# Prompt attention: work units on three PSUM bank pairs, branch outputs on two banks

## The diff under test

Units go round three pairs of banks (0 to 5) instead of two, so a unit waits for the reader of the unit three back. The branch outputs have banks 6 and 7 instead of 4 to 7, so the first value matmul of a group waits for the copy of the group two back instead of four. ScalarE copies an output bank two exponentials after its group's last one instead of three. The copies in SBUF stay four.

```diff
--- before.py
+++ after.py
@@ -895,6 +895,7 @@
     stored = [sem(f"stored{u}") for u in (0, 1)]
 
     ORDER = (CMP, WIN, SEL)
+    PAIRS = 3
 
     def key_blocks(i):
         return [(CMP, 0)] + [(WIN, b) for b in range(max(0, i - 4), i + 1)] + [(SEL, b) for b in range(i + 1)]
@@ -959,7 +960,7 @@
     summed_by = [adder[:s + 1].count(adder[s]) for s in range(len(scores))]
 
     def out_bank(i, br):
-        return 4 + (3 * i + ORDER.index(br)) % 4
+        return 6 + (3 * i + ORDER.index(br)) % 2
 
     def sync(sp):
         sp.dma_start(tri, d["tri"]).then_inc(consts_loaded, 16)
@@ -1016,13 +1017,13 @@
         pe.wait_ge(keys_high, 2)
 
         def bank_free(n):
-            if n >= 2:
-                before = units[n - 2]
+            if n >= PAIRS:
+                before = units[n - PAIRS]
                 if before[0] == "score":
                     pe.wait_ge(probs_ready, score_number[before] + 1)
                 else:
                     pe.wait_ge(units_read, other_number[before] + 1)
-            return 2 * (n % 2)
+            return 2 * (n % PAIRS)
 
         def full(n, i, g, c):
             pe.wait_ge(q_high, i + 1)
@@ -1088,8 +1089,8 @@
         def values(s):
             _, i, br, b = scores[s]
             group = group_of[scores[s]]
-            if s == first_of[group] and group >= 4:
-                pe.wait_ge(outs_read, group - 3)
+            if s == first_of[group] and group >= 2:
+                pe.wait_ge(outs_read, group - 1)
             pe.wait_ge(probs_ready, s + 1)
             v = res["cv"] if br == CMP else res["vs"][:, b] if br == SEL else res["vw"][:, WINDOW // P + b]
             for kv in range(KVH):
@@ -1144,7 +1145,7 @@
             act.wait_ge(values_summed, last_of[group] + 1)
             if group >= 4:
                 act.wait_ge(outs_used, group - 3)
-            nc.scalar.activation(outs[:, group % 4], ps[:, 4 + group % 4], ACT.Copy).then_inc(outs_read, 1)
+            nc.scalar.activation(outs[:, group % 4], ps[:, 6 + group % 2], ACT.Copy).then_inc(outs_read, 1)
 
         stage(0)
         act.wait_ge(consts_loaded, 64)
@@ -1157,15 +1158,15 @@
             if s >= NP:
                 act.wait_ge(values_summed, s - NP + 1)
                 act.wait_ge(summed[adder[s - NP]], summed_by[s - NP])
-            bank = 2 * (n % 2)
+            bank = 2 * (n % PAIRS)
             nc.scalar.activation(prob[:, s % NP].rearrange("p a n -> p (a n)"),
                                  ps[:, bank:bank + 2].rearrange("p a n -> p (a n)"), ACT.Exp, scale=ATT_SCALE
                                  ).then_inc(probs_ready, 1)
             for group in last_of:
-                if last_of[group] == s - 3:
+                if last_of[group] == s - 2:
                     keep_out(group)
         for group in last_of:
-            if last_of[group] > len(scores) - 4:
+            if last_of[group] > len(scores) - 3:
                 keep_out(group)
 
     def vector(dve):
@@ -1216,7 +1217,7 @@
         def edge(n, i, br, b, place):
             dve.wait_ge(unit_ready, n + 1)
             w = HD if br == CMP else P
-            banks = ps[:, 2 * (n % 2):2 * (n % 2) + 2, 0:4 * w].rearrange("p a (g n) -> p a g n", g=4)
+            banks = ps[:, 2 * (n % PAIRS):2 * (n % PAIRS) + 2, 0:4 * w].rearrange("p a (g n) -> p a g n", g=4)
             to = by_head(nm[:, i % 2])[:, :, 0:GRP] if br == CMP else parts[:, br - 1, place]
             nc.vector.tensor_reduce(to, banks, AX.X, ALU.max).then_inc(units_read, 1)
             if ("edge", i, br, b, place) == maxima_units(i)[0][-1]:
@@ -1235,11 +1236,11 @@
 
         def turn(n, i):
             dve.wait_ge(unit_ready, n + 1)
-            diagonal(bd[:, i % 2], 2 * (n % 2), -1.0).then_inc(units_read, 1)
+            diagonal(bd[:, i % 2], 2 * (n % PAIRS), -1.0).then_inc(units_read, 1)
 
         def finish(n, i, part):
             dve.wait_ge(unit_ready, n + 1)
-            bank = 2 * (n % 2)
+            bank = 2 * (n % PAIRS)
             if part == 0:
                 nc.vector.tensor_copy(sums[0:HD], ps[0:HD, bank]).then_inc(units_read, 1)
             elif part == 1:
```

## The program it belongs to

```python
def nsa_prompt(q, qr, kvc, kvs, kvw, cmp_params):
    o_cmp, p_cmp = cmp_branch(qg, kvc, tpos, cmp_params)   # compressed keys
    ...
    def item(args):                                        # one block of 128 queries
        ...
        o_s = sel_attend(q_blk, g, ib, okb, tq)            # selected blocks
        o_w, _ = shared_attend(q_blk, wk[:, 0], wk[:, 1], window_mask(tq, wpos))
        return o_s, o_w
...
def masked_softmax(s, ok):
    m = jnp.max(jnp.where(ok, s, NEG), axis=-1, keepdims=True)
    e = jnp.exp(jnp.where(ok, s - m, NEG))
    return e / jnp.maximum(jnp.sum(e, axis=-1, keepdims=True), 1e-30)
...
gate = jax.nn.sigmoid(g_nsa)                               # per token, head and branch
o_a = gate[..., 0, :] * o_cmp + gate[..., 1, :] * o_slc + gate[..., 2, :] * o_win
```

## The kernel as it stood

| what | value |
|---|---|
| time, median of 3 runs | 2718.17 us (2713.99 to 2720.05) |
| the profiled execution, span | 2711.4 us |
| TensorE busy in the span | 2244.9 us (83%) |
| VectorE busy in the span | 1280.6 us (47%) |
| ScalarE busy in the span | 987.7 us (36%) |
| the exponentials of the prompt stage, 74 | first at 631.4 us, last at 960.8 us |

### Its profile

How to read it: one execution, slowest core, us unless ns; L and a number is a source line. 1 busy time by engine, 2 the same in 40 slices (tenths; PEclk the granted TensorE clock), 3 DMA queues, 4 the chain that set the end, 5 groups by cost and what they waited for, 6 DMA issues and landing times.

```text
span 2711.4 us, 33498 instructions
## 1 busy us (share of the span) xinstructions
PE 2244.9 (83%) x12663; PEld 1665.0 (61%) x12663; DVE 1280.6 (47%) x2026; ACT 987.7 (36%) x1276; POOL 215.9 (8%) x191
## 2 busy tenths in 40 slices
PE   8999999968898958888888156989915999999980
PEld 7999999964444425555554044645514888888870
DVE  4310332214555422322323593322335999999965
ACT  3111111111232213333333533103415777877852
POOL 0000000000211210010000001000020111111102
PEclk9999999977898979999999577889957999999995
DMA  4232333323000052344430306242209999999957
GB/s 156 98 129 74 125 136 113 140 66 130 8 9 5 4 207 92 133 161 175 166 161 9 130 23 189 85 143 93 93 18 361 410 414 415 408 416 416 414 205 294
DMA packets 108757, 462.52 MB, mean 171 GB/s; under 512 B 20784, under 2 KB 53472, under 8 KB 90776
## 3 DMA queue, kind: packets, MB, share of 16 engines
q1 hardware_dynamic: 73112, 321.68, 31.1%
q0 software_dynamic: 12448, 93.35, 8.4%
q10 hardware_dynamic: 23104, 46.20, 4.5%
HBM read 389.03 MB, written 79.05 MB: 173 GB/s over the span
## 4 chain that ended last, share of the span: by engine, by line
PE 72%; DVE 11%; DMA 7%; ACT 5%; issue 3%; POOL 1%; SPq 1%; ACTq 1%; DVEq 0%; POOLq 0%; PEldq 0%
PE ps L244 12%; PE ps L246 11%; PE ps L245 11%; PE ps L1435 8%; PE ps L2368 5%; PE ps L2293 4%; PE ps L1097 2%; PE ps L1079 2%; ACT arena L1577 2%; DMA arena<-in_rope 1%; PE ps L2787 1%; PE ps L1562 1%; PE ps L1422 1%; DMA arena<-scratch_zT 1%; ACT arena L1595 1%
## 5 line engine op out<-in xcount | busy, mean ns | idle before, releaser
L2919 DVE TENSOR_TENSOR e_low<-e_raw,e_high 128x2048 fp32r<-128x2048 f32 x192 | 430.6, 2285 | 57.1 <-ACT e_high L2857 57.1
L2857 ACT ACTIVATE e_high<-e_raw 128x2048 fp32r<-128x2048 f32 x192 | 356.7, 1912 | 18.9 <-ACT arena L2876 18.9
L1435 PE MATMUL ps<-arena 128*128 128x510 f32 (+1 forms) x512 | 229.2, 599 | 8.3 <-ACT arena L1577 8.3
L244 PE MATMUL ps<-e_high,e_x_high 128*128 128x512 f32 x512 | 203.9, 398 | 10.1 <-DVE e_low L2919 7.5
L246 PE MATMUL ps<-e_high,e_x_low 128*128 128x512 f32 x512 | 201.3, 393 | 0.0
L245 PE MATMUL ps<-e_low,e_x_high 128*128 128x512 f32 x512 | 200.9, 392 | 0.0
L244 PE MATMUL ps<-h_high,wc_high 128*128 128x352 f32 x576 | 187.1, 325 | 1.3 <-ACTq L602 1.3
L245 PE MATMUL ps<-h_low,wc_high 128*128 128x352 f32 x576 | 185.5, 322 | 0.0
L246 PE MATMUL ps<-h_high,wc_low 128*128 128x352 f32 x576 | 185.5, 322 | 0.0
L244 PE MATMUL ps<-w_high,h_high 128*128 128x256 f32 (+1 forms) x576 | 173.8, 302 | 7.8 <-DVE w_low L428 4.9
L246 PE MATMUL ps<-w_high,h_low 128*128 128x256 f32 (+1 forms) x576 | 172.6, 300 | 0.0
(11 more groups left out here) (526 smaller groups left out, 4095.6 us busy)
## 6 DMA issues: line engine op xcount, KB each, us to landing
e_raw<-in_w_gate SPq DMA_DIRECT2D x32, 2048.0 KB, 10.2
e_raw<-in_w_up SPq DMA_DIRECT2D x32, 2048.0 KB, 9.6
e_raw<-in_w_down SPq DMA_DIRECT2D x32, 2048.0 KB, 10.5
scratch_yb<-arena ACTq DMA_DIRECT2D x32, 512.0 KB, 10.8
scratch_zT<-arena ACTq DMA_DIRECT2D x24, 528.0 KB, 2.7
wc_raw<-in_w_cols SPq DMA_DIRECT2D x24, 512.0 KB, 5.5
arena<-in_x_all SPq DMA_DIRECT2D x18, 512.0 KB, 3.7
scratch_yb<-arena SPq DMA_DIRECT2D x16, 512.0 KB, 5.4
```

What stands on the lines that cost most here:

```text
L244: nc.tensor.matmul(out, ah, bh, start=start, stop=False)
L1435: ins = nc.tensor.matmul(ps[:, 4 + c, 0:n], w1[:, c, m], turned_x[:, c, s2, KVH * part:KVH * part + n], start=(m == 0), stop=(m == 15))
L2857: nc.scalar.activation(high[m][:, c], raw[m][u][:, c], ACT.Copy).then_inc(high_ready[m], 1)
L2919: nc.vector.tensor_tensor(low[m][u][:, c], raw[m][u][:, c], high[m][:, c].bitcast(F32), ALU.subtract).then_inc(split_ready[m], 1)
```

## Measured

Faster: a run takes 1.6% less time than it did.

The changed kernel took 2669.49 us (median of 4 runs, 2668.67 to 2675.92) against 2716.08 us for the kernel before (4 runs, 2713.74 to 2720.05). The ratio is 0.9838 with a 95% interval of 0.9822 to 0.9854: 47 us less, where 21 us had been forecast.

What follows compares the result with a forecast made beforehand. The prediction took TensorE as setting the pace, waiting mostly for its own PSUM. It summed 10 us (VectorE waits) + 3 (exponential) + 10 (clock) - 2 (output banks) = 21 us of gain, so 2697 us, range 2674 to 2713.

Steps and rivals of the forecast that it cites:

- the right engine and the right wait: Prompt stage: TensorE sets the pace and waits for PSUM until VectorE or the exponential has read the unit two back, 23.7 us.
- The step that failed most: the clock: Four of eight 40 us stretches of TensorE lose some 23 us at half speed; fewer gaps return 10 us.
- The waits behind VectorE: TensorE's prompt-stage waits for the row maxima of lines 1212 and 1221, 14.7 us: two thirds removed, 10 us.
- The second step that failed: the waits behind the exponential: TensorE's 9.0 us of prompt-stage waits for the exponential: a third removed, 3 us; the rest moves to the value matmuls.
- The deduction for the output banks: With two output banks, a group's first value matmul follows the eviction two groups back or the exponential: 2 us lost.
- The strongest way to a loss: Waits move to value matmuls and evictions, clock falls as often: about 2722 us; chance within 0.2% 0.11, slower 0.06.

## Looking back

### Why the prediction was wrong: right mechanism, clock and short waits sized too low

**The main cause.** TensorE had to wait until the unit two back was read, and with a third pair of banks it waits far less: 11.5 us in all instead of 31.9 between the first and the last exponential of the prompt stage. With all three pairs kept and only that wait put back on every unit, the kernel took 2717.6 us, as long as the kernel before (ratio 1.001, interval 0.9994 to 1.0025). With two pairs and only the output half of the change it took 2713.9 us (ratio 0.9997, 0.9988 to 1.0007). The 44.8 us gained in that stretch are 20.5 us of TensorE's idle time and 24.3 us of matmuls that ran at full clock instead of half.

**The direction held.** The prediction named the right engine and the right wait, and it held that VectorE, little more than half busy, could catch up. It gave 2697 us (2674 to 2713), 21 us of gain; 2669.49 us were measured, 47 us of gain and below the range.

**The step that failed most: the clock.** The prediction took 23 us as the cost of the low clock, counted from four stretches of 40 us only, and let 10 us of it return. The whole stretch from the first to the last exponential, 330 us at a mean clock of 0.91, was 59 us at half speed, a cost of 29 us, and 24.3 us returned. The clock was not spread like the idle time: it lay in six falls of the clock. Four of them, some 17 us of the cost, followed waits of 2.0 to 3.1 us of a score for VectorE's maxima (819 to 831, 839 to 851, 880 to 889 and 900 to 909.5 us, at mean clocks of 0.57, 0.57, 0.62 and 0.64). The other two, some 12 us, had no wait of that length ahead of them, and both are gone. After the change two falls are left, behind the two remaining waits of 2.5 us, and cost some 5 us (811 to 819 us at 0.57, 862 to 867 us at 0.66). These costs are estimates from the length and the clock of each stretch.

With the wait put back only behind units that VectorE reads, TensorE idled 14.2 us more and its matmuls took 17.3 us longer (clock 0.93). With it put back only behind scores, it idled 9.4 us more and the matmuls took 1.1 us longer (clock 0.98) in the profiled execution, which was the fastest of four. So the clock that returned was no fixed share of the idle time that went away, and the prediction had taken a share.

The Trainium skill ("TensorE: Matmul & The Clock Gate", section "A second HAM failure mode: psum-queue depth-cycling") tells of a kernel that cycles through PSUM banks and idles between groups of matmuls, so that the clock goes up and down. This kernel's trace agrees in part: the clock went up and down, with 59 us at half speed with two pairs and 11 us with three. But in the profiled execution with the short waits behind scores put back, waits of at most 1.1 us, it stayed at 0.98.

**The waits behind VectorE.** Of 14.7 us that scores waited for VectorE's maxima the prediction took two thirds as removed, 10 us. That was about right. Only 0.8 us of these waits are left, but two waits of 2.5 us of the unit behind such a score are new; over all of TensorE's waits for VectorE, 19.4 us became 9.3. Putting the wait back behind these units alone brought 14.2 us of idle time, more than these 10.1 us: the longest wait was then 3.5 us, against 3.1 in the kernel before.

**The second step that failed: the waits behind the exponential.** Of 9.0 us that the full units waited for the exponential the prediction took a third as removed, 3 us, because the value matmuls need the same exponential two units later. It counted only one line of the trace; two others, of 1.9 and 1.6 us, make it 12.5 us. In the changed kernel only the value matmuls wait for the exponential, 2.2 us, so 10.3 us went away. Putting the wait back behind scores alone brought 9.4 us of idle time. The argument was right that some of it moves, but little does: an exponential takes 1.02 us, and the longest wait of a value matmul for one is 0.6 us.

**The deduction for the output banks.** The prediction charged 2 us for value matmuls that follow the copy of an output bank or an exponential. Nothing in the changed kernel's trace waits for the copy of an output bank (591 ns in the median, 24 times), and the output half alone changed nothing. The strongest way to a loss, waits that merely move to the value matmuls and the copies of the output banks, came to those 2.2 us.

**Where the long waits come from.** Ahead of the 3.09 us wait in the kernel before, VectorE did this beside GpSimd (timeline: start, duration, engine, line):

```profile
836.28 0.69 DVE L1265 TENSOR_TENSOR arena<-ps,arena 128x512 f32<-128x512 f32 x1 [1.43 <-PE ps L1122]
836.52 2.37 POOL L1000 TENSOR_TENSOR arena<-arena 128x1024 f32<-128x1024 f32 x1 [3.56 <-ACT arena L1161]
837.12 2.32 DVE L1270 TENSOR_TENSOR arena<-arena 128x512 f32<-128x512 f32 x1
839.48 0.69 DVE L1273 TENSOR_TENSOR arena<-arena 128x512 f32<-128x512 f32 x1
```

The addition of line 1270 took 2.32 us while GpSimd added, and the addition of the same size behind it 0.69 us. VectorE then still had the reductions to do for which TensorE waited. The time after the wait shows what it cost (length, busy times, clock):

```profile
842.00:850.00 8.00, 8.00 (x42) 5.07 (x38) 1.92 (x2) 1.02 (x1) 0.00 (x0) 0.50 0.09 21
850.00:856.00 6.00, 5.78 (x42) 3.38 (x42) 3.68 (x5) 1.12 (x2) 0.00 (x0) 0.99 0.00 0
```

Eight microseconds of matmuls without a gap ran at half speed: that cost some 4 us more, as an estimate from these rows, behind a wait of 3.09 us. Four of the six falls of the clock in the kernel before followed such waits of a score, of 2.0, 3.1, 2.0 and 3.0 us.

**What stays open.** Two falls of the kernel before, near 635 and 693 us, had no wait of 2 us ahead of them, but several shorter ones close together. Both are gone after the change. The traces of the runs with half of the waits put back show which half brings them (length, busy times, clock). The kernel before:

```profile
631.40:646.00 14.60, 12.87 (x69) 8.45 (x69) 6.67 (x14) 1.43 (x2) 1.04 (x1) 0.64 0.19 74
692.00:708.00 16.00, 14.21 (x65) 7.77 (x65) 5.00 (x10) 2.66 (x4) 4.71 (x2) 0.57 0.00 1
```

With the wait put back behind units that VectorE reads:

```profile
635.80:651.20 15.40, 14.81 (x72) 9.45 (x74) 6.57 (x14) 1.53 (x2) 1.04 (x1) 0.51 0.17 69
651.20:814.00 162.80, 149.00 (x848) 68.46 (x846) 97.13 (x144) 47.56 (x58) 32.66 (x17) 1.00 0.03 7
```

With the wait put back behind scores:

```profile
633.10:648.00 14.90, 13.24 (x93) 7.53 (x95) 7.92 (x16) 4.08 (x6) 2.07 (x2) 0.99 0.20 80
648.00:820.00 172.00, 157.86 (x913) 73.39 (x913) 105.35 (x156) 49.21 (x58) 38.76 (x19) 1.00 0.04 8
```

The low clock at the start of the stage came back with the waits behind VectorE alone, though TensorE idled only 0.6 us there, and not with the waits behind scores, where it idled 1.7 us. The fall near 693 us came back with neither half alone; with both it was there (0.57 from 692 to 708 us). What makes these two stays open; at the start of the stage the idle time went the other way. That GpSimd's additions make the long waits is read from the trace and was not tried by moving them.

### What to carry to other kernels

Where an engine waits for a buffer that an engine with spare time must free, one more buffer can return most of the wait, if the average load of the other engine leaves room: here 20.5 of 32.7 us of idle time. Add up every line of that engine's waits, the small ones too. Price a TensorE wait twice: its length, and the matmuls behind it that run at half clock, read from the granted clock over the whole stretch. List the falls of the clock one by one with what stood ahead of each; here four of six, some 17 of 29 us, followed a wait of 2 us or more. PSUM banks that are released long before their next use, as the output banks were here, are the place to take that buffer from.

### What the runs showed of the hardware that was not expected

The price of waits did not go by their sum. With waits of at most 1.1 us put back, 9.4 us of added idle time came with 1.1 us of slower matmuls, in the fastest of four executions. With waits of up to 3.5 us put back, 14.2 us came with 17.3 us, of which some 7 us lay in a stretch of 15.4 us with only 0.6 us of idle time.

After a long wait the low level lasted even while TensorE was busy throughout: ten microseconds after waits of 3.5 and 3.4 us had a mean clock of 0.53 and 0.52.

VectorE's addition of two SBUF operands of 128 x 512 took 0.69 us alone and up to 2.33 us beside a GpSimd addition of 2.37 us; the multiplication with one operand in PSUM that overlapped the start of the same GpSimd addition kept its 0.69 us. The Trainium skill ("SBUF — State Buffer", section "Who interferes with whom") says that a VectorE instruction with two SBUF inputs and a GpSimd instruction that reads SBUF share a port, and the later one blocks until the first is done. The trace agrees: the addition of line 1270, which takes 0.69 us alone, ended 0.55 us after GpSimd's (839.44 against 838.89 us).
